# Token sums of the down projection on GpSimd: one wide instruction for each sum of a part instead of one for each pair of tiles

## The edit

For each of parts 1 to 3 the loop over tile pairs goes: each of the four operations is issued once, over all tile pairs of the part (128 x 7 x 272, 128 x 5 x 272, 128 x 7 x 272 elements), so 12 instructions take the place of 76, in the same order and on the same elements. `s_ats` counts 4 a part, and TensorE's four waits ask for the instruction that each product needs: 2 (t2) before the third product, 3 (b22 - b12) before the fourth, 1 (t1) before the fifth, 4 (t4) before the seventh, instead of the whole part before each.

```diff
--- before.py
+++ after.py
@@ -1815,7 +1815,7 @@
                 if c == 0:
                     a_ready = [(s_at, 7 * (KEPT - 1) + r) for r in (1, 6, 5, 4, 2, 7)]
                 else:
-                    a_ready = [(s_ald[c - 1], X_DONE + 16)] * 2 + [(s_ats, 2 * (f0 + n))] * 4
+                    a_ready = [(s_ald[c - 1], X_DONE + 16)] * 2 + [(s_ats, 4 * (c - 1) + r) for r in (2, 3, 1, 4)]
                 if c + 1 < len(PARTS):
                     with pe.Fori(0, 4) as i:
                         for k in range(2):
@@ -3262,17 +3262,15 @@
             store(O[18][0, :, 0:PREV - NT, :], A["state_conv"][0, :, NT:PREV, :])
             for c in range(1, len(PARTS)):
                 at = part_tiles[c].rearrange("p (m j) t -> p j m t", j=2)
+                b11, b12, b21, b22 = [at[:, j, :, h * HALF:(h + 1) * HALF] for j in range(2) for h in range(2)]
+                t1, t2, t4 = part_sums[c]
                 pool.wait_ge(s_ald[c - 1], X_DONE + 16)
-                for m in range(PARTS[c][1] // 2):
-                    b11, b12, b21, b22 = [at[:, j, m, h * HALF:(h + 1) * HALF] for j in range(2) for h in range(2)]
-                    t1, t2, t4 = [x[:, m, :] for x in part_sums[c]]
-                    n = 4 * (PARTS[c][0] // 2 + m)
-                    pool.tensor_tensor(t1, b12, b11, ALU.subtract).then_inc(s_ats, 1)
-                    pool.wait_ge(s_ats, n + 1)
-                    pool.tensor_tensor(t2, b22, t1, ALU.subtract).then_inc(s_ats, 1)
-                    pool.tensor_tensor(b12, b22, b12, ALU.subtract).then_inc(s_ats, 1)
-                    pool.wait_ge(s_ats, n + 2)
-                    pool.tensor_tensor(t4, b21, t2, ALU.subtract).then_inc(s_ats, 1)
+                pool.tensor_tensor(t1, b12, b11, ALU.subtract).then_inc(s_ats, 1)
+                pool.wait_ge(s_ats, 4 * c - 3)
+                pool.tensor_tensor(t2, b22, t1, ALU.subtract).then_inc(s_ats, 1)
+                pool.tensor_tensor(b12, b22, b12, ALU.subtract).then_inc(s_ats, 1)
+                pool.wait_ge(s_ats, 4 * c - 2)
+                pool.tensor_tensor(t4, b21, t2, ALU.subtract).then_inc(s_ats, 1)
             turned(pool, end_of("ffs"))
             store(O[9][0, 0], FSR[0:2, :], s_fss)
             store(O[19][0].rearrange("b t c -> (b t) c"), FSR[2:18, :], s_fss)
```

## The computation

```python
def conv_ffn(h, prev, w_gate, w_up, cw, cb, w_down):
    g = h @ w_gate
    ext = jnp.concatenate([prev, g], axis=1)
    a = jax.nn.silu(causal_dwconv(ext, cw, cb)) * (h @ w_up)
    return a @ w_down, ext[:, ext.shape[1] - (FFN_CONV_W - 1):]
...
    x = x + f
```

## Baseline

| | us |
|---|---|
| median of 3 runs | 3173.21 |
| lowest, highest | 3172.01, 3177.24 |
| the profiled execution | 3172.01, span 3170.3 |
| PE busy | 3082.8 (97%) |
| DVE busy | 1593.4 (50%) |
| ACT busy | 365.0 (12%) |
| POOL busy | 161.6 (5%), 220 instructions |

### One profiled run, no edit

The page is one execution under the profiler, slowest core; times in us unless marked ns, Lnnn a source line. Parts: engine busy times, 40 slices in busy tenths (PEclk is TensorE's granted clock), DMA queues, the critical chain, the costliest instruction groups (busy, mean ns, idle before and its releaser), DMA issues.

```text
span 3170.3 us, 39828 instructions
## 1 busy us (share of the span) xinstructions
PE 3082.8 (97%) x14482; PEld 2488.1 (78%) x14482; DVE 1593.4 (50%) x3134; ACT 365.0 (12%) x889; POOL 161.6 (5%) x220
## 2 busy tenths in 40 slices
PE   8999999999889999999999999999999999999998
PEld 7888887788546885777888888888888878888786
DVE  7899352354656435346444444444444465345434
ACT  3000121110542002120000000000000000000012
POOL 0000000100021000000000000000000032011011
PEclk9999999999999999999999999999999999999999
DMA  7222234340238214622222222222232234232322
GB/s 235 67 66 79 71 94 123 99 132 22 80 100 289 82 64 160 223 98 95 92 93 86 94 95 98 93 86 93 86 99 95 71 106 141 78 120 82 98 70 80
DMA packets 300935, 327.99 MB, mean 103 GB/s; under 512 B 12520, under 2 KB 280428, under 8 KB 298527
## 3 DMA queue, kind: packets, MB, share of 16 engines
q1 hardware_dynamic: 295066, 300.52, 30.0%
q0 software_dynamic: 5760, 26.03, 2.5%
HBM read 301.96 MB, written 33.72 MB: 106 GB/s over the span
## 4 chain that ended last, share of the span: by engine, by line
PE 77%; DVE 2%; ACT 2%; issue 1%; DMA 0%; DVEq 0%; SPq 0%; ACTq 0%
PE ps L1010 59%; PE ps L1365 6%; PE ps L981 2%; PE ps L1757 2%; PE ps L1602 2%; PE ps L1256 2%; PE ps L1404 1%; ACT xT_region_b L2051 1%; PE ps L1392 0%; PE ps L1393 0%; PE ps L1334 0%; PE ps L1448 0%; PE ps L1503 0%; ACT xT_region_b L1865 0%; PE ps L1781 0%
## 5 line engine op out<-in xcount | busy, mean ns | idle before, releaser
L1010 PE MATMUL ps<-xT_region_b,weight_ring 128*128 128x272 f32 x2752 | 650.2, 392 | 1.1 <-DVE weight_ring L2324 1.1
L1010 PEld LDWEIGHTS ps<-xT_region_b,weight_ring 128*128 128x128 f32 x2752 | 522.6, 190 | 109.0 <-issue 1.5
L1010 PE MATMUL ps<-region_f 128*128 128x272 f32 x1856 | 444.8, 392 | 0.0
L1010 PEld LDWEIGHTS ps<-region_f 128*128 128x128 f32 x1856 | 352.6, 190 | 72.7
L1010 PE MATMUL ps<-region_f,weight_ring 128*128 128x272 f32 x1184 | 283.7, 392 | 0.0
L986 PE MATMUL ps<-xT_region_b,weight_ring 128*128 128x272 f32 x1216 | 279.9, 393 | 1.6 <-ACT region_f L1865 1.0
L986 PEld LDWEIGHTS ps<-xT_region_b,weight_ring 128*128 128x128 f32 x1216 | 230.7, 190 | 49.5 <-issue 2.2
L1010 PEld LDWEIGHTS ps<-region_f,weight_ring 128*128 128x128 f32 x1184 | 224.9, 190 | 46.3
L1010 PE MATMUL ps<-xT_region_b,v_tok 128*128 128x272 f32 x928 | 222.5, 392 | 0.0
L1877 ACT ACTIVATE ext<-ps 128x272 f32<-128x272 f32 x84 | 33.4, 397 | 1585.6 <-PE ps L1010 1573.8
L1010 PEld LDWEIGHTS ps<-xT_region_b,v_tok 128*128 128x128 f32 x928 | 176.3, 190 | 36.3
(11 more groups left out here) (427 smaller groups left out, 3597.6 us busy)
## 6 DMA issues: line engine op xcount, KB each, us to landing
weight_ring<-in_w_ffn_gate SPq DMA_DIRECT2D x44, 1024.0 KB, 4.9
weight_ring<-in_w_ffn_up SPq DMA_DIRECT2D x44, 1024.0 KB, 5.1
weight_ring<-in_w_in SPq DMA_DIRECT2D x36, 1024.0 KB, 5.3
weight_ring<-in_w_ffn_down SPq DMA_DIRECT2D x32, 896.0 KB, 5.7
weight_ring<-in_w_out SPq DMA_DIRECT2D x16, 1024.0 KB, 5.2
gated_spill<-region_c SPq DMA_DIRECT2D x19, 544.0 KB, 6.3
weight_ring<-in_w_ffn_down SPq DMA_DIRECT2D x16, 640.0 KB, 4.7
region_f<-in_cache_k_cmp SPq DMA_DIRECT2D x64, 128.0 KB, 2.0
```

The lines of the kernel that those rows point to most:

```text
L1010: mm = pe.matmul(prod(k, r), lhs[:, t, :], rhs[:, t, :], start=(t == 0), stop=(t == m - 1))
```

## Forecast, written ahead of the run

TensorE, busy 97% of the span, was taken to bound the kernel; 3173.2 us minus about 0.8 from a shorter wait for weight sums gave 3172.4 us, range 3169.5 to 3176.5.

## Measured

The edit cost 0.73% of the run time.

The changed kernel takes 3197.24 us (median, 3196.31 to 3198.40), beside 3173.80 us of the kernel before in the same runs: ratio 1.0073, 95% interval 1.0055 to 1.0090. It is slower by 23.4 us.

The account below looks back on a forecast made before the run.

Parts of the forecast that it names:

- neither GpSimd's earlier end nor the finer thresholds: Token sums of parts 1 to 3: GpSimd finishes part 1's 47 us before TensorE reads them, so no direct gain.
- The cost of a wide instruction: On GpSimd: 2.1 ns a column and 0.19 us fixed, so 1904 columns take about 4.2 us, four 17 us.
- the contention between GpSimd and VectorE: VectorE's weight sums beside GpSimd's token sums: both run at half pace, 1.11 us instead of 0.55 alone.
- the term of TensorE's wait: TensorE's waits for weight sums during GpSimd's 24.5 us: one of two goes, a gain of 0.5 to 1 us.
- the first of the two waits: TensorE waiting for VectorE's weight sum beside GpSimd's part 1 sums: stays or grows slightly.
- the rival that a wide instruction shuts VectorE out: Part 0: VectorE is blocked 4.2 us per wide instruction, about 12 us more, 3185 us; slower had chance 0.06.
- room in parts 1 and 2: VectorE's weight sums beside TensorE's parts 1 and 2: VectorE has room, and no wait is seen there.

## Afterwards

### Why the prediction was wrong

The prediction said 3172.4 us, no change; measured were 3197.24 against 3173.80 us. The main cause: while one of GpSimd's token sums runs (inputs and output in SBUF), a VectorE instruction with two SBUF inputs stands until it has ended. The wide instructions made each such stand 4.3 us long instead of 0.76, which held up VectorE's weight sums and, through them, TensorE. (The down projection is worked in parts 0 to 3, and GpSimd makes a part's token sums while TensorE works on the part before.) With the order of the sums and the thresholds of TensorE's waits as in the changed kernel but single tile pairs on GpSimd the kernel took 3174.67 us, ratio 1.000 (0.999 to 1.001), and with two tile pairs at a time (1.33 us an instruction) 3181.57 us, beside 3175.21 us of the kernel before in the same runs.

- That neither GpSimd's earlier end nor the finer thresholds would move the end directly was right: with both kept and only the width undone, nothing was gained or lost.
- The cost of a wide instruction, put at 4.2 us from a line through 272 and 544 columns, was right: 4.22 us for the first, and up to 4.79 where VectorE's instructions came in between.
- The step that failed is how the contention between GpSimd and VectorE was read, and with it the term of TensorE's wait: the first of the two waits beside GpSimd's sums in part 0, 0.99 us before, was said to stay or grow slightly and became 10.58 us, and one of 9.18 us came up in part 2, where none was forecast. A weight sum of 384 columns took 0.55 us alone and 1.11 beside GpSimd; this was taken for two engines at half pace, and the rival that a wide instruction shuts VectorE out was put aside with it, with a chance of 0.06 for slower. But the starts and ends in the kernel before already told it. Its timeline in part 0:

```profile
2587.89 0.95 POOL L3272 TENSOR_TENSOR region_f<-xT_region_b,region_f 128x272 f32<-128x272 f32 x1
2588.26 0.99 DVE L2328 TENSOR_TENSOR region_f<-region_f,weight_ring 128x384 f32<-128x384 f32 x1
2588.80 1.07 POOL L3273 TENSOR_TENSOR xT_region_b<-xT_region_b 128x272 f32<-128x272 f32 x1
2589.18 1.11 DVE L2331 TENSOR_TENSOR weight_ring<-weight_ring 128x384 f32<-128x384 f32 x1
```

  GpSimd's instructions end at 2588.84 and 2589.87 us, VectorE's at 2589.25 and 2590.29, each 0.41 or 0.42 us after them. VectorE did not run slowly, it waited for the end and then ran; GpSimd's next instruction in its turn took 1.07 instead of 0.76 us. Half pace would also have made GpSimd's about 1.5 us. With instructions of nearly equal length, taking turns and sharing in proportion can give VectorE the same durations; with 4.3 us beside 0.44 or 0.55 they don't: adds of 4.00 and 3.97 us and a weight sum of 4.55. The Trainium skill, page "SBUF — State Buffer", section "SBUF: two separate sides", calls the ports that VectorE and GpSimd have in common "an **exclusive lock**, not a bandwidth split", held for a whole instruction; the trace agrees, with 3.97 us for an add of 0.44. VectorE's adds with one input in PSUM took 0.43 us inside GpSimd's instruction and weren't held.
- The rival had the right mechanism, and its price of 12 us was near for part 0, which lost 10.4. It was too low as a whole because the prediction gave VectorE room in parts 1 and 2. What a part can bear is how long before TensorE's need the second weight sum is ready. Undisturbed, in the kernel before, that is 0.46 us in part 0 (sum ends at 2578.26, product starts at 2578.72), 2.85 in part 1 (2694.48, 2697.33) and 1.59 in part 2 (2828.65, 2830.24). For part 1 the prediction came out right: with only part 2's sums wide (made beside part 1, where a pair of output tiles lasts 22.5 us) three stands of about 3 us cost nothing that the runs can tell, 3175.88 against 3175.21 us. But there the transfer landed so that only adds were held, and they used the margin up: the next weight sum ended 0.24 us before TensorE's product began. For part 2 (16 us a pair) it was wrong: with only part 3's sums wide the kernel took 3190.43 us, 15.2 more. There GpSimd's sums began just ahead of the weight sums, and three of the four were held; that too is where the transfer happened to land.
- A term that the sum left out is TensorE's clock. After each of the two long waits the granted clock was 0.50 and the first matmuls took about twice as long: 6 in 3.06 us instead of 1.61, 10 in 4.87 instead of 2.45. With two tile pairs at a time a wait of 2.13 us was enough: the 6 matmuls behind it took 2.96 us, while behind one of 2.00 us they took 1.61. By the page "TensorE: Matmul & The Clock Gate" of the Trainium skill, section "Part 1: The HAM clock gate", an idle array falls from 2.4 to 1.2 GHz; the trace agrees, with 0.50 granted from 2600 to 2608 us.

The sum as the profile has it: in parts 0 and 1 waits of 10.58 + 0.18 us in place of 0.99 + 0.89, and about 1.5 us at half clock, 10.4 us; in part 2 the pair of output tiles with the wait takes 28.45 us (2856.01 to 2884.46) in place of 16.04 (2839.41 to 2855.45), 12.4 us, of which about 3 are matmuls at half clock and the rest is the wait (shown as 9.18 us). Together that is 22.8 us; the medians differ by 23.4.

### What to carry to other kernels

Fewer and wider instructions on GpSimd aren't free when VectorE is on the way to the critical engine: the length of one GpSimd instruction is the delay that every VectorE instruction with two SBUF inputs can meet, so size it by the slack of VectorE's most urgent result, not by GpSimd's own overhead. When two engines are both slower together, compare the ends of their instructions, not only the durations: an end that follows the other's by a constant is waiting, not sharing. And a wait of TensorE can cost more than its length: here the matmuls behind waits of 10.58, 9.18 and even 2.13 us started at half clock, while those behind waits of 0.9 to 2.00 us did not.

### What the hardware showed that was not expected

Under this contention the two engines take turns one for one: each of GpSimd's wide instructions let just one such VectorE instruction through at its end, so three urgent weight sums in a row took 4.82, 4.70 and 4.83 us, although they are 0.82 us each. The wait for the other engine is shown inside the instruction's duration and not as idle time before it, so that VectorE's busy time rose by 20.5 us with the same work.
